# Activation and vector steps set between the two load items of a slot, and a front that begins with hi products

### What does this kernel compute?

```python
u = rms_norm(h, norm_pre)
qa, ka, va, za, qg, kg, vg, zg, lr, ga, gg = split_cols(u @ w_in)
...
y_a = (oa * jax.nn.silu(za)) @ w_branch_attn
log_a = jax.nn.log_sigmoid((lr @ w_forget_up + b_forget).astype(jnp.float32)) / GLA_TAU
og, new_state = gla_mix(qg, kg, vg, log_a, state)
og = rms_norm(og.astype(h.dtype), gla_norm).reshape(B, T, GLA_DV)
y_g = (og * jax.nn.silu(zg)) @ w_branch_gla
merged = jax.nn.sigmoid(ga + b_gate[:D_MODEL]) * y_a + jax.nn.sigmoid(gg + b_gate[D_MODEL:]) * y_g
h = h + rms_norm(merged @ w_out, norm_post)
```

### Which lines change?

In slots after the first kv slot that have two items, ACT and DVE split the first item, do the steps, and then split the second. In the start slot, ACT squares the four half tiles of x in place of POOL; PE's first products use only hi of the weight, and the products with its lo come behind; the low-rank products, their weights' split and the reductions of squares move to later places, and the load of the low-rank weights moves from ACT's queue to the end of the first eight loads of SP's.

```diff
-        STEPS_FIRST = (AT["out"] + 1,)
+        def items_before_steps(tau):
+            if tau == AT["out"] + 1:
+                return 0
+            n = len(ITEMS_OF.get(tau, ()))
+            return 1 if tau > AT["kv"] and n == 2 else n
...
                     load(i)
+                    if i == len(START_BUFFERS) - 1:
+                        sp.dma_start(lr_raw[:], w_lr).then_inc(s_lrw, 16)
...
                         if j % 4 == 0:
                             wait_item(pe, ITEM["x", n, j // 4])
+                        if (n, j) == (0, 0):
+                            pe.wait_ge(s_hi, ITEM["wk", 0] + 1)
+                            for k in range(2):
+                                for q, xt in enumerate((hi, lo)):
+                                    pe.matmul(bank[K_BANK[0]][:, :], xt[0][:, k], wk_hi[:, k], start=k == 0 and q == 0, stop=False)
+                            wait_item(pe, ITEM["wk", 0])
+                            for k in range(2):
+                                pe.matmul(bank[K_BANK[0]][:, :], hi[0][:, k], wk_lo[:, k], start=False, stop=False)
+                            continue
                         if n == 0:
                             wait_item(pe, ITEM["wk", j])
                         keys_of(n, j // 4, [2 * j % HK, 2 * j % HK + 1])
-                    if j % 4 == 3:
-                        if j == 3:
+                    if j in (4, 7):
+                        if j == 4:
                             pe.wait_ge(s_lrlo, 2)
                         for n in range(2):
-                            low_rank_of(n, j // 4).then_inc(s_used, 1)
+                            low_rank_of(n, j // 7).then_inc(s_used, 1)
                 pe.wait_ge(s_set, 2)
-                for n in range(2):
-                    squares_of(n)
+                squares_of(0)
...
                 keys_of(n, h, range(HK))
+                if (n, h) == (2, 0):
+                    squares_of(1)
...
-            act.dma_start(lr_raw[:], w_lr).then_inc(s_lrw, 16)
...
                 act.activation(flat(hi[slot][:])[:, 0:n], raw[RAW_AT[i]][:, 0:n], ACT.Copy).then_inc(s_hi, 1)
+                if i in X_ITEMS[:4]:
+                    act.activation(flat(squares_place(i)[:]), raw[RAW_AT[i]][:], ACT.Square).then_inc(s_sq, 1)
...
-                if tau in STEPS_FIRST:
-                    steps(tau - 1)
-                for i in ITEMS_OF.get(tau, ()):
+                items = ITEMS_OF.get(tau, ())
+                first = items_before_steps(tau)
+                for i in items[:first]:
                     hi_part(i)
                     if tau == AT["kv"] + 1:
-                        other_tokens_rounded(ITEMS_OF[tau].index(i))
-                    if i == 6:
+                        other_tokens_rounded(0)
+                        other_tokens_rounded(1)
+                    if i == 8:
                         lr_hi()
-                if tau not in STEPS_FIRST:
-                    steps(tau - 1)
+                steps(tau - 1)
+                for i in items[first:]:
+                    hi_part(i)
...
-                for i in ITEMS_OF.get(tau, ()):
+                for i in items[:first]:
                     lo_part(i)
-                    if i == 4:
+                    if i == 7:
                         lr_scaled()
-                    if i == 6:
+                    if i == 8:
                         lr_lo()
-                    if i == 9:
-                        reduce_squares(X_ITEMS[0])
-                    if i == 10:
-                        reduce_squares(X_ITEMS[1])
+                    if i == ITEM["x", 2, 0]:
+                        reduce_squares(X_ITEMS[3])
                 if tau == 0:
-                    reduce_squares(X_ITEMS[2])
-                    reduce_squares(X_ITEMS[3])
+                    for q in range(3):
+                        reduce_squares(X_ITEMS[q])
                 if tau == 1:
                     constants()
-                if tau not in STEPS_FIRST:
-                    steps(tau - 1)
+                steps(tau - 1)
+                for i in items[first:]:
+                    lo_part(i)
...
-                    if ITEMS[i][0] == "x":
+                    if ITEMS[i][0] == "x" and tau > 0:
                         pool.wait_ge(s_raw[RAW_AT[i]], 16 * RAW_COUNT[i])
-                        if i not in ITEMS_OF[0]:
-                            pool.wait_ge(s_red, 1 if x_count[i] == 5 else x_count[i] - 1)
+                        if x_count[i] == 5:
+                            pool.wait_ge(s_sq, 4)
+                        pool.wait_ge(s_red, 1 if x_count[i] == 5 else x_count[i] - 1)
```

### What does the profiler show before the change?

The page is one execution under the profiler, slowest core; times in us unless marked ns, Lnnn a source line. Parts: engine busy times, 40 slices in busy tenths (PEclk is TensorE's granted clock), DMA queues, the critical chain, the costliest instruction groups (busy, mean ns, idle before and its releaser), DMA issues.

```text
span 686.3 us, 13640 instructions; the slowest of 8 cores (678.4 to 686.3 us)
## 1 busy us (share of the span) xinstructions
PE 647.5 (94%) x5274; PEld 531.6 (77%) x5274; DVE 540.0 (79%) x766; ACT 413.9 (60%) x727; POOL 270.9 (39%) x239
## 2 busy tenths in 40 slices
PE   2999999999899999999999999899999999989994
PEld 1876777764344798999888998778788998878994
DVE  5978877854757548445999989999999978998895
ACT  5514343666456535444644458788788977776781
POOL 2335452202000024000134128988888424653653
PEclk9999999999999999999999999999999999999997
DMA  8741121436324576755754489777799898888981
GB/s 255 238 160 63 53 71 62 126 132 210 109 81 124 162 205 201 230 162 172 246 166 164 143 267 317 246 249 276 244 333 307 286 311 304 296 278 297 323 316 65
DMA packets 44080, 141.51 MB, mean 206 GB/s; under 512 B 5116, under 2 KB 9852, under 8 KB 43888
## 3 DMA queue, kind: packets, MB, share of 16 engines
q1 hardware_dynamic: 43728, 140.49, 63.1%
q10 hardware_dynamic: 288, 0.15, 0.1%
HBM read 137.80 MB, written 2.82 MB: 205 GB/s over the span
## 4 chain that ended last, share of the span: by engine, by line
PE 60%; POOL 16%; issue 10%; DVE 7%; ACT 3%; DMA 3%; SPq 1%; POOLq 0%; DVEq 0%; ACTq 0%
PE banks L555 19%; PE banks L560 9%; PE banks L471 9%; PE banks L632 7%; POOL s L1599 6%; POOL bias L1598 5%; POOL mb L1543 2%; PE banks L611 2%; DVE low L1140 2%; PE banks L596 2%; POOL yw L1539 2%; DMA raw<-in_x_slab 1%; PE banks L480 1%; DMA raw<-in_w_gk 1%; PE banks L614 1%
## 5 line engine op out<-in xcount | busy, mean ns | idle before, releaser
L1140 DVE TENSOR_TENSOR low<-raw,parts 128x1024 bf16<-128x1024 f32 (+1 forms) x232 | 294.4, 1292 | 71.1 <-ACT parts L917 69.2
L917 ACT ACTIVATE parts<-raw 128x1024 fp32r<-128x1024 f32 (+1 forms) x246 | 255.4, 1048 | 122.5 <-PE banks L560 45.8
L555 PE MATMUL banks<-u_own,parts 128*128 128x272 f32 x1216 | 190.3, 299 | 6.0 <-DVE za L1262 2.5
L555 PEld LDWEIGHTS banks<-u_own,parts 128*128 128x128 f32 x1216 | 160.8, 189 | 19.4 <-issue 6.4
L560 PE MATMUL banks<-u_b,low 128*128 128x136 bf16 x1216 | 98.3, 224 | 0.0
L471 PE MATMUL banks<-wk_hi,parts 128*128 128x512 f32 x224 | 75.3, 409 | 13.2 <-DVE wk_lo L1134 13.2
L560 PEld LDWEIGHTS banks<-u_b,low 128*128 128x128 bf16 x1216 | 71.3, 98 | 8.8
L632 PE MATMUL banks<-kd_hi,parts 128*128 128x512 f32 x112 | 65.4, 584 | 3.5 <-DVE ku L1251 3.0
L471 PEld LDWEIGHTS banks<-wk_hi,parts 128*128 128x128 f32 x224 | 43.2, 193 | 28.0 <-DVE wk_lo L1134 13.1
L1610 POOL TENSOR_TENSOR sq<-raw 128x1024 f32<-128x1024 f32 x14 | 32.9, 2353 | 65.9 <-DVE red L1146 44.5
L1599 POOL COPY s<-nsink 68x1 f32<-68x1 f32 x32 | 47.8, 1494 | 0.5
(11 more groups left out here) (216 smaller groups left out, 1008.4 us busy)
## 6 DMA issues: line engine op xcount, KB each, us to landing
raw<-in_w_tiles SPq DMA_DIRECT2D x216, 512.0 KB, 4.9
raw<-in_x_pre SPq DMA_DIRECT2D x14, 512.0 KB, 4.8
raw<-in_x_slab SPq DMA_DIRECT2D x16, 448.0 KB, 4.2
raw<-in_w_gk SPq DMA_DIRECT2D x8, 512.0 KB, 9.8
xu_oth<-in_x_oth SPq DMA_DIRECT2D x1, 1472.0 KB, 11.6
xu_own<-in_x_own SPq DMA_DIRECT2D x1, 1088.0 KB, 10.7
x_res<-in_x_own SPq DMA_DIRECT2D x1, 1088.0 KB, 9.2
out_y<-o_out SPq DMA_DIRECT2D x4, 272.0 KB, 2.2
```

Of the source, the lines that this page charges most:

```text
L555: pe.matmul(out[:, 0:2 * OWN], hi[slot][:, k], flat(ut[:, h * HK + k]), start=first and k == 0, stop=False)
L917: act.activation(flat(hi[slot][:])[:, 0:n], raw[RAW_AT[i]][:, 0:n], ACT.Copy).then_inc(s_hi, 1)
L1140: dve.tensor_tensor(flat(low_place)[:, 0:n], raw[RAW_AT[i]][:, 0:n], flat(hi[slot][:])[:, 0:n].bitcast(f32), ALU.subtract).then_inc(s_lo, 1)
```

### How fast was the old version?

| | |
|---|---|
| time, median of 3 runs | 688.05 us (687.77 to 688.92) |
| the profiled execution's own time | 688.11 us |
| its span, slowest core | 686.3 us (cores 678.4 to 686.3) |
| PE busy | 647.5 us, 94% |
| DVE busy | 540.0 us, 79% |
| ACT busy | 413.9 us, 60% |
| POOL busy | 270.9 us, 39% |
| first matmul starts at | 13.18 us |
| granted PE clock, mean of the slowest core | 0.991 |

### What was predicted before the run?

PE was taken to bound the kernel, busy for 94% of the span. From 688.05 us, 3.0 us at the front and 2.5 us in the slots were taken off, giving 682.5 us, range 677 to 687.

### Faster or slower?

The kernel now needs 0.55% less time.

The changed kernel takes 684.54 us against 688.05 us. Some executions of either kernel are slower, with one die at a lower clock; without these the ratio of the two is 0.9945, 95% interval [0.9925, 0.9964], so some 3.8 us less. The profiled execution spans 680.9 us on its slowest core against 686.3 us; over the eight cores the mean span falls from 682.2 to 677.7 us. PE is busy for 646.7 us (647.5 before), so no work went away: waits did.

What follows compares the result with a forecast made beforehand.

Steps and rivals of the forecast that it cites:

- The front, 3.0 us: Start slot: PE begins on hi products at about 10 us instead of 13.18 us, saving 3.0 us.
- the squares on ACT for a condition of the gain: Start slot: without POOL squaring beside it, a lo pair takes about 1.37 us instead of 3.05, from the first on.
- The front's gain should last through the prefix: After the start to the prefix's end: PE is almost never idle, so the 3.0 us from the earlier start is kept.
- The slots, 2.5 us: Products leave PSUM before the second split: 2.5 us saved of 8.3 us of PE's waits on yb and za.
- In the branch slots themselves the order changes nothing: Branch slots: DVE is full with two splits of 3.22 us, yb and the merge's lo part; the order does not shorten that.
- In attention, nothing: Attention slots: PE and DVE are both near full, so no gain is counted there.
- POOL's merge work stretches the splits in the branch slots: Branch slots: two splits take 3.22 us against 2.35 us in an attention slot, stretched by POOL's merge work beside them.
- The way to a slower kernel: Attention: DVE in the steps delays the second split; PE runs dry about 0.3 us in each of 32 slots, giving 692.5 us.

### Why was the prediction right in direction, and where its steps missed?

The prediction was 682.5 us, 5.5 us less, in two terms: 3.0 us at the front and 2.5 us in the slots. Measured were 684.54 us, a ratio of 0.9945 [0.9925, 0.9964], or 3.8 us less. Both terms came out smaller than forecast.

The main cause of the gain is a front in which DVE works without POOL beside it. With the squares of x put back on POOL and everything else kept, the ratio was 0.9981 [0.9965, 0.9997], so about 2.5 of the 3.8 us were gone, although PE's first matmul still came 1.48 us after the first weight piece was taken up, just as with the change. That is also what the new order of the slots gave without the new front, 0.9981: the other moves of the front, kept in that run, show no gain of their own without this one. The second cause is the slot order; the front without it gave 0.9976.

- **The front, 3.0 us because PE starts at about 10 us instead of 13.18.** PE did start at 9.73 us. The step that failed is to price the term by the first matmul: an earlier start is kept only as far as the later pieces come in time, and DVE's splits decide that. On one core at full clock the first matmul came 3.1 us sooner after the first weight piece's hi part (1.48 us instead of 4.61), but the last low-rank products of the start slot only 2.4 us sooner (28.74 instead of 31.09); the medians of the eight cores, 28.74 and 30.90, give 2.2 us. The prediction held the squares on ACT for a condition of the gain, and rightly: with them on POOL the four cores at full clock took 30.06 to 30.97 us, and on one of them PE stopped 2.73 us for DVE's splits where it stops 0.33 us with the change. What the start on hi products adds is less sure: without it the ratio was 0.9958 [0.9941, 0.9975], which overlaps the change's, and on the four cores that had the same clock with the new front and without this part of it, the time was 0.1 to 2.0 us longer. The move of the low-rank weights' load was not tried by itself; the first weight piece was taken up at 7.48 us in the mean of the cores, against 8.14 before, and whether that is its doing is not shown.
- **The front's gain should last through the prefix.** It did: the changed kernel led by 3.05 us at the end of the start slot and by 3.05 us at the end of the prefix, on the slowest core. That 3.05 is close to the forecast 3.0 is in part luck, as 0.36 us of it came with an earlier landing of the first weights.
- **The slots, 2.5 us out of 8.3 us of PE's waits on yb and za** (products that DVE copies out of PSUM, in the branch slots and ahead of attention). Matched matmul by matmul it was 1.8 us. The step that failed is that the sum had only waits that go and none that come: those on yb and za fell by 3.2 us, more than counted, but PE then waited 1.6 us for the second splits, which now come behind the steps, and 1.0 us more for the lo part of the merged values. In the branch slots themselves the order changes nothing, as foretold: a slot takes 3.70 us in either kernel, and DVE is busy for 28.00 of 28.00 us. What was gained is at the edges: 1.6 us where the branch slots begin, with 1.0 us of it handed back where they end. Putting that one slot back moved the wait from the merge to yb and saved nothing.
- **In attention, nothing.** Its steady part was the same to 0.14 us. The entry to it, where the waits on za stood, became 0.8 us shorter. The kv slots also became 0.8 us shorter, which the prediction had not counted, and 0.5 us was lost right behind them: what is left of it came by luck.
- **POOL's merge work stretches the splits in the branch slots.** Shown: with that work cut to 8 of 136 columns, the rest left out, the two splits took 2.37 us instead of 3.23, a slot 3.08 us instead of 3.70, and the ratio was 0.9831.
- **The way to a slower kernel, DVE standing in the attention steps with the second split behind it.** It appears only as those 1.6 us of waits on second splits in all, far from the 10 us feared.

The Trainium skill, in SBUF — State Buffer, under Who interferes with whom, says that a DVE instruction with two SBUF inputs and a GpSimd instruction that reads SBUF hold each other up, the later one waiting for the whole of the earlier. The trace agrees: with the squares on POOL, DVE's split, which reads two SBUF operands, was released at 5.62 us while a square ran, and ended 1.08 us after the square's end, close to the 1.23 us for the whole split without a square beside it.

### What carries over to other kernels?

When an engine waits at the start for prepared pieces, price an earlier first instruction by the last piece that the stage needs, not by the first. Before moving steps around on a full engine, look at what stretches its instructions: here four squares moved from POOL to ACT were worth about 2 us, no less than the new order of a whole kernel's slots, and of what was tried in the branch slots only less work on POOL helped. The new order paid at the edges of stages and not inside one that DVE fills, and it brought waits of its own, which belong in the sum.

### What did the runs show of the hardware?

A POOL operation of 8 columns took 1.27 us while DVE split beside it, nearly as long as the 1.34 us of its full 136 columns, so its length in the profile went with the split beside it and hardly with its size. The operation before it, which began when DVE's split did not yet run, fell with its size, from 0.78 to 0.22 us.
